# Thirteen unread identity products per chunk in the tail of the recurrent branch

## What was changed

Seven products go between the two halves, ahead of the wait for the new state; three go ahead of the wait for the copy of u, in each half. That is 13 in each of 4 turns. Each multiplies the 128x128 identity with a 128x128 block of the residual, in float32, into `t_bank[1]`; nothing waits for them or reads them, and the next real product into that bank starts afresh.

```diff
+                def stay_busy(count):
+
+                    for n in range(count):
+                        pe.matmul(t_bank[1][:, n % 4 * P:(n % 4 + 1) * P], core.ident[:], core.resid[:, n % DB, 0:P], start=True, stop=True)
+
...
                 for par in range(2):
                     p, now = rows(par), state[par]
+                    if par:
+                        stay_busy(7)
                     pe.wait_ge(s_ready, i * 2 + (par + 1))
...
                     ins_.then_inc(u_done, 1)
+                    stay_busy(3)
                     pe.wait_ge(u_copied, i * 2 + (par + 1))
```

## The computation

```python
def wkv7_scan(r, w, k, v, a, b):
    """S_t = S_{t-1} diag(w_t) + (S_{t-1} a_t) b_t^T + v_t k_t^T,  y_t = S_t r_t."""
    def step(S, inp):
        r_t, w_t, k_t, v_t, a_t, b_t = inp
        sa = jnp.einsum('bhij,bhj->bhi', S, a_t)
        S = S * w_t[:, :, None, :] + sa[..., None] * b_t[:, :, None, :] + v_t[..., None] * k_t[:, :, None, :]
        y_t = jnp.einsum('bhij,bhj->bhi', S, r_t)
        return S, y_t
    ...
```

## Baseline

| what | value |
|---|---|
| median of three runs | 4117.29 us |
| profiled execution, its own time | 4109.66 us |
| its span in the trace | 4107.9 us |
| TensorE busy (PE) | 3841.0 us, 94% |
| mean granted TensorE clock, whole span | 0.963 of full |
| granted clock, 2130 to 2160 and 2160 to 2190 us | 0.86 and 0.80 |
| granted clock, 2190 to 2220 us | 1.00 |
| granted clock, 2220 to 2250 us | 0.73 |
| granted clock, 2310 to 2340 us | 0.72 |
| granted clock, 2370 to 2400 us | 0.84 |

### One profiled run, no edit

The page is one execution under the profiler, slowest core; times in us unless marked ns, Lnnn a source line. Parts: engine busy times, 40 slices in busy tenths (PEclk is TensorE's granted clock), DMA queues, the critical chain, the costliest instruction groups (busy, mean ns, idle before and its releaser), DMA issues. The chain is left out here.

```text
span 4107.9 us, 48749 instructions
## 1 busy us (share of the span) xinstructions
PE 3841.0 (94%) x18759; PEld 3124.4 (76%) x18759; DVE 2171.4 (53%) x2860; ACT 1506.5 (37%) x2382; POOL 412.6 (10%) x354
## 2 busy tenths in 40 slices
PE   7999888889999999999988889999999999977999
PEld 5788655667788878887778867888888887866887
DVE  4998444556543454445844555344344644355653
ACT  4564444444332332222622223223343323244322
POOL 2672122210000000001221200000000000000000
PEclk9999899999999999999998989999999999988999
DMA  5334532323333333333300023333222333400332
GB/s 170 86 123 131 166 100 94 105 74 91 89 90 96 97 93 98 95 99 88 105 14 0 0 77 102 95 95 94 92 82 78 97 98 88 137 18 10 93 97 87
DMA packets 588884, 364.06 MB, mean 89 GB/s; under 512 B 16647, under 2 KB 570455, under 8 KB 588199
## 3 DMA queue, kind: packets, MB, share of 16 engines
q1 hardware_dynamic: 583136, 349.67, 28.6%
q10 hardware_dynamic: 5575, 11.97, 0.8%
HBM read 345.70 MB, written 15.89 MB: 88 GB/s over the span
## 5 line engine op out<-in xcount | busy, mean ns | idle before, releaser
L1144 PE MATMUL later_bank<-arena 128*128 128x512 f32 (+1 forms) x6792 | 1449.4, 375 | 31.8 <-DVE arena L1117 27.2
L1144 PEld LDWEIGHTS later_bank<-arena 128*128 128x128 f32 x6792 | 1204.9, 190 | 271.8 <-DVE arena L1117 40.3
L1144 PE MATMUL middle_bank<-arena 128*128 128x512 f32 x4944 | 1141.8, 392 | 24.9 <-DVE arena L2596 9.9
L1109 ACT ACTIVATE arena<-arena 128x1024 fp32r<-128x1024 f32 (+2 forms) x526 | 545.2, 1037 | 1594.1 <-PE later_bank L1144 769.8
L1144 PEld LDWEIGHTS middle_bank<-arena 128*128 128x128 f32 x4944 | 927.2, 188 | 241.3 <-DVE arena L1117 26.6
L1117 DVE TENSOR_TENSOR arena<-arena 128x1024 fp32r<-128x1024 f32 (+2 forms) x526 | 639.5, 1216 | 568.9 <-ACT arena L1109 568.0
L1144 PE MATMUL front_bank<-arena 128*128 128x512 f32 (+3 forms) x1776 | 353.5, 360 | 14.0 <-DVE arena L1117 10.4
L1144 PEld LDWEIGHTS front_bank<-arena 128*128 128x128 f32 (+1 forms) x1776 | 295.9, 190 | 67.2 <-DVE arena L1117 12.9
L1292 POOL TENSOR_TENSOR arena<-arena 128x512 f32<-128x512 f32 x120 | 178.1, 1484 | 154.3 <-ACT arena L1497 137.6
L1626 DVE SCALAR_TENSOR_TENSOR arena<-arena,columns 128x512 f32<-128x512 f32 x120 | 131.6, 1152 | 4.3 <-DVE arena L1569 0.8
L1603 DVE SCALAR_TENSOR_TENSOR arena<-front_bank,columns,arena 128x510 f32<-128x510 f32 (+1 forms) x224 | 126.4, 625 | 4.0 <-ACT arena L1433 3.2
(11 more groups left out here) (486 smaller groups left out, 3741.5 us busy)
## 6 DMA issues: line engine op xcount, KB each, us to landing
arena<-in_w_in SPq DMA_DIRECT2D x90, 512.0 KB, 3.8
arena<-in_ffn_w_gate SPq DMA_DIRECT2D x76, 512.0 KB, 3.7
arena<-in_ffn_w_up SPq DMA_DIRECT2D x76, 512.0 KB, 3.7
arena<-in_w_mlp SPq DMA_DIRECT2D x64, 512.0 KB, 3.9
arena<-in_w_ada SPq DMA_DIRECT2D x48, 512.0 KB, 5.3
arena<-in_ffn_w_down SPq DMA_DIRECT2D x48, 512.0 KB, 3.7
ssd_cum_rows<-scratch_cum SPq DMA_DIRECT2D x64, 256.0 KB, 6.0
arena<-in_gm_w_in SPq DMA_DIRECT2D x32, 512.0 KB, 3.8
```

The source lines that it names most:

```text
L1109: act.activation(self.high[q % self.AHEAD][:, 0:kb * cols], self.raw[g % RING][:, 0:kb * cols], ACT.Copy).then_inc(self.high_done, 1)
L1144: ins = pe.matmul(out, still, moving, start=first and n_pass == 0, stop=last and n_pass == 2)
```

## Timing with the edit

The kernel now needs 0.69% less time.

| | before | after |
|---|---|---|
| median of 6 runs each, us | 4119.15 (4109.65 to 4124.15) | 4090.09 (4085.84 to 4099.96) |
| ratio of after to before | | 0.9931, 95% interval 0.9918 to 0.9945 |
| span of the profiled execution, us | 4107.9 | 4088.0 |
| mean granted clock over the span | 0.963 | 0.969 |

The kernel became faster by 0.7%, about 28 us. In the changed kernel the lines behind the loop's head are numbered higher: L844 is the unread product, L859 is the old L852, L868 the old L861, L875 the old L867, L993 the old L985, L880 the old L872.

A forecast was written before the change was run, and what follows sets the result against it. The tail was taken to be bound by a chain TensorE, ScalarE, TensorE, VectorE, with TensorE mostly at half clock. Keeping the clock in some three turns of four gave 4117 less about 21, 4096 us; range 4084 to 4117 us.

The forecast's parts named there:

- The size of a fall: Branch's tail: 17 us at 1.2 GHz, 15 us of it products taking 7.5 us at full clock; four turns, 30 us.
- The clock kept in three turns of four: Tails of the four turns: clock kept in some three, or falling later than now; about 21 us off 4117 us.
- That the fillers are free at full clock: TensorE's waits: seven products take 0.8 of 1.63 us, three 0.36 of 0.68 us; no other engine waits for them.
- still just fit: Same waits at half clock: about 0.21 us a product, 1.5 us for seven and 0.64 us for three.
- The unfilled wait of 0.78 us ahead of the next turn: Wait ahead of L794 gets no filler; named as a reason the clock may not hold in every turn.
- The other fear, the fall in the first turn behind a wait of 0.68 us: First turn: clock fell at 2151.9 us behind this short wait, among half-array products, so filling waits might not hold it.
- The rival, that products on half of the array carry the tail and the clock falls anyway: All four tails: clock falls in every turn, time stays at 4117 us; chance of within 0.2% 0.29.
- The way to slower, up to 11 us: Tails: clock falls and half-clock fillers delay the chain, at most 4 x 13 x 0.21 = 11 us, 4128 us; chance 0.03.

## Looking back

### Why the prediction was right in its direction and short in its size

The prediction was 4096 us (4084 to 4117 us), with faster as the likeliest; the measured median is 4090.09 us. The prediction put the gain down to TensorE's clock in the tails, and that is the main cause of the outcome: TensorE kept its clock at 2.4 GHz through the four tails of the recurrence, where it had fallen to 1.2 GHz for some 17 to 20 us each. TensorE waits in each tail 0.68 us for each of two copies of u and 1.63 us for the new state; the three products go into the short waits, the seven into the long one. The granted clock over windows around the four tails went from 0.73, 0.80, 0.81 and 0.79 to 1.00, 1.00, 1.00 and 0.96, and the loop, from the first tail to the stage behind it, from 258.0 to 232.2 us. That it took the fillers' 128 columns, and not their mere presence, is shown by the same kernel with one column per product: the clock fell in all four turns and the gain was gone (4127.04 us).

**The size of a fall, 15 us of products at half clock, so 7.5 us a turn and 30 us in all: about right.** From the first product of a tail to the next turn's first product it was 20.4 to 21.5 us and is 15.5 us, a gain of 4.9 to 6.0 us, and there the first 32 records gained another 1.7 us: 6.6 to 7.7 us. The last turn gained 4.8 us, and 2.7 us more in the stage behind the loop. Together that is 28.5 us; "30 us if no fall came" was the right ceiling.

**The clock kept in three turns of four, 21 us: this term was mis-sized, and it is the step that failed.** It was kept in all four, and the gain was about 28 us. (Three times 7.5 us would have been 22.5 us; the 21 us allow 7 us a turn.) What surely was wrong is the price of a product. The prediction took 19 records in 2.29 us for 19 products and concluded that the fillers cover half of each wait (0.8 of 1.63 us, 0.36 of 0.68 us). But a float32 product is two records, of 0.13 to 0.14 us each: the seven took 1.76 us and the three 0.86 us, and the waits were filled completely. That the complete filling kept the fourth turn is likely, not shown. With three and one product in the places of seven and three, which is the filling that the prediction had in mind, the clock was kept in three turns and fell in one; but that is one traced execution, and its runs (4093.77 us, 4088.00 to 4101.11 us) overlap those of the change. So that 4096 us came as near to 4090 us as it did is partly luck: the reason given for the fourth turn's fall rested on fillers at half their true length.

**That the fillers are free at full clock: wrong for the same reason, but small.** They run past the end of the waits. The state's increment starts 1.94 us behind the products of u instead of 1.82 us, in both halves, and the second half 3.74 us behind that instead of 3.68 us: 0.3 us a turn, 1.2 us in all. At half clock, where the prediction had seven products at 1.5 us and three at 0.64 us "still just fit", seven take 3.3 us and three 1.6 us, and neither fits.

**The unfilled wait of 0.78 us ahead of the next turn, feared by the prediction:** it is still there in the changed kernel, and the clock was 1.00 on both sides of it in every turn that has it. The other fear, the fall in the first turn behind a wait of 0.68 us, lay at 2151.8 us in the kernel before (the prediction read 2151.9 us), and is gone too.

**The rival, that products on half of the array carry the tail and the clock falls anyway: refuted.** With the same 13 products on only 64 of 128 rows the kernel took 4088.62 us and no tail lost the clock. Nor did the tail's own products, which were left as they are, bring a fall once the waits held fillers. With 13 products of one column each, TensorE was shown as busy without a gap from the first product of the tail to its last, and the clock fell in every turn; the kernel took 4127.04 us, 1.0024 of before (1.0011 to 1.0036). The Trainium skill, "TensorE: Matmul & The Clock Gate", section "The HAM clock gate", says that the gate has two settings and that they follow how busy the engine has recently been. The two levels agree with every window here; "busy" must not be read as the busy time of a profile, as the one-column kernel shows, and the measurement decides.

That one-column products did not hold the clock may also bear on the fall in the first turn of the kernel before, behind a wait of only 0.68 us. Some of the products ahead of it stream few columns for the time they take: eight records with 64 columns took 1.10 us (L855), while eight records with 128 columns took 1.04 us (L852). That such products and the short wait together bring the fall is argued from the one-column run; no run changed those products alone. And it can't be the whole story: the same products and the same wait stand in all four turns of the kernel before, and in three of them the clock was 1.00 there and fell only in the wait for the new state. Why one turn differs from the others stays open.

**Both places are needed.** With the seven between the halves alone the kernel took 4107.30 us (ratio 0.9974, 0.9961 to 0.9986): the clock fell in each turn behind the short wait and, in the turn looked at closely, came back after 6.8 us. With the threes alone it took 4119.41 us (0.9993, 0.9973 to 1.0013), no gain: in the traced execution the fall came in the long wait or within about 0.7 us behind it, in every turn. Three of its ten runs were faster (4094.98 to 4102.38 us) at a higher mean clock, so one place alone sometimes does part of the work.

**The way to slower, up to 11 us, if the clock falls with fillers in place:** the one-column kernel is this case. Its records cost 0.22 us each at half clock and its loop is 13.5 us longer than that of the kernel before. Fillers that failed to hold the clock were not free.

### What to carry to other kernels

Where a chain across engines leaves TensorE waits of a microsecond between thin products (few rows or columns), look at the granted clock in windows of 2 us, not at the busy share: between 2220 and 2250 us TensorE was 85% busy here (25.52 of 30 us) at a mean clock of 0.73. Unread products in the waits can hold the clock; here products of 128 columns did, on 128 rows or on 64, and products of one column did not. Size them by records, not by calls (a float32 product is two). Too much cost 0.3 us a turn here, while a turn that lost the clock cost 4.5 us with five fillers in it and 6.6 to 7.7 us with none; and fillers that don't hold the clock can make the kernel slower.

### What the runs showed of the hardware

- A product that streamed one column took hardly less than one that streamed 128: six records took 0.76 us from first start to the next instruction (2238.89 to 2239.65 us) against 0.86 us (2230.52 to 2231.38 us) at full clock, and 0.22 us a record against 0.23 us at half clock. The six weight loads of 128 columns that go with them took 0.74 us in both, nearly the whole of the 0.76 us.
- Fillers over 64 rows lasted nearly as long as over 128: six records took 0.93 us against 0.94 us and fourteen 1.72 us against 1.83 us, though the product behind the six could start 0.77 us after the first of them (2227.95 to 2228.72 us) instead of 0.86 us. The Trainium skill, "TensorE: Matmul & The Clock Gate", section "LDWEIGHTS (loading the stationary operand)", says that the time of a load follows its columns and not its rows; the trace agrees: the six loads took 0.74 us and the fourteen 1.64 us with 64 rows as with 128.
- The clock came back while only half-speed fillers and the 64-row products ahead of them ran without a gap (2242 to 2248 us in the kernel with the seven products between the halves alone), but not in the second half's thin products, which ran for 10 us in the kernel before (2234 to 2244 us) with one wait of 0.68 us. Why it came back in the one case and not in the other is left open.
- With identical code ahead of it, the loop was reached between 2147.2 and 2162.8 us in seven traces. A span alone would have told of a gain of 19.9 us, where the loop and the stage behind it gained 28.5 us.
